# Causal mask as a TensorE product, and the one-hot product and sums of top-k on Pool, in a hybrid attention and expert-retrieval layer

### What does this kernel compute?

```python
# attention (with 512 tokens and n_top = 8 blocks the selected branch is full causal attention, and so is the window)
p = softmax(where(k_pos <= q_pos, q @ k.T * scale, NEG_INF));  o = p @ v

# expert retrieval, per token and head
sc = einsum('thcd,hcnd->thcn', q, subkeys)               # two lists of 128 scores
sv, si = top_k(sc, 16)                                   # values and indices of each list
cand = sv[:, :, 0, :, None] + sv[:, :, 1, None, :]       # 16 x 16 candidates
best, bi = top_k(cand, 16)
i1 = take_along_axis(si[:, :, 0], bi // 16)              # "place": which of the 16 indices
i2 = take_along_axis(si[:, :, 1], bi % 16)
eidx = i1 * 128 + i2
gate = softmax(best)
h = einsum('td,tkd->tk', xc, u[eidx]);  a = gate * gelu(h)
y = einsum('tk,tkd->td', a, v[eidx])                     # 128 experts per token
```

### Which lines change?

The causal mask of a score tile is no longer added by VectorE; a second product, of the identity with the mask, is accumulated by TensorE into the same PSUM range. For every head of top-k but the first three of tile 0, `place` is cut in two: VectorE makes the one-hot array, Pool multiplies it by the indices and sums it in four halving steps, and VectorE forms the expert number in `place_end`, a group (four gathers) later; the turn of the indices and their copy move by a group too. `pool_plan` puts Pool's part after the last gather whose slot is free by then. Since `atmp` now holds the one-hot array for longer, later tiles use `att_o` for the scratch that was in `atmp`.

```diff
 def put_topk(put, n, gap, turn=1, out=1):
     h = n // 3
-    put(gap, "dve", ("keys", "cand", "place")[n % 3], h)
+    shared = turn > 1
+    put(gap, "dve", ("keys", "cand", "place_begin" if shared else "place")[n % 3], h)
     if n % 3 == 2:
         put(gap, "dve", "gates", h)
+        if shared:
+            gap += GRP
+            put(gap, "dve", "place_end", h)
         if h % 2:
             put(gap + turn, "pe", "q_turn", h // 2)
             put(gap + out, "dve", "q_out", h // 2)

+def pool_plan():
+    plan = {}
+    for t in range(TILES):
+        for q in range(NQ):
+            for tile, step in INSIDE[t][q]["dve"]:
+                if step[0] == "place_begin":
+                    n = t * NQ + q
+                    while n + 1 < TILES * NQ and slot_at(n + 1)[1] <= t * NQ + q:
+                        n += 1
+                    plan.setdefault(n, []).append((tile, step[1]))
+    return plan

@@ Pool, after the issue of gather n
+                    for _, _ in picks.get(n, ()):
+                        count += 1
+                        pool.wait_ge(place_begun, count)
+                        oh = onehot.rearrange("p c k j -> p (c k) j")
+                        nc.gpsimd.tensor_tensor(onehot, onehot, sif[:].unsqueeze(2).to_broadcast([P, 2, TOPK, TOPK]),
+                                                ALU.mult).then_inc(onehot_out, 1)
+                        for k, width in enumerate((8, 4, 2, 1)):
+                            pool.wait_ge(onehot_out, 4 * (count - 1) + k + 1)
+                            nc.gpsimd.tensor_tensor(oh[:, :, 0:width], oh[:, :, 0:width], oh[:, :, width:2 * width],
+                                                    ALU.add).then_inc(picked if width == 1 else onehot_out, 1)

@@ TensorE, scores
                 nc.tensor.matmul(wide[:, use % 2, 0:(t + 1) * P], qT[rows, j, t * P:(t + 1) * P],
-                                 kT[rows, b, 0:(t + 1) * P], start=True, stop=True).then_inc(wide_full[use % 2], 1)
+                                 kT[rows, b, 0:(t + 1) * P], start=True, stop=False, skip_group_check=True)
+                nc.tensor.matmul(wide[:, use % 2, t * P:(t + 1) * P], ident[:], causal[:], start=False, stop=True,
+                                 skip_group_check=True).then_inc(wide_full[use % 2], 1)

@@ VectorE, branch_out, att_norm, norm2: scratch atmp -> spare(t)
+            def spare(t):
+                return att_o if t else atmp[:]

@@ VectorE, row_max
-                own = wide[:, use % 2, t * P:(t + 1) * P]
-                then(v.tensor_tensor(own, own, causal[:], ALU.add))

@@ VectorE, place (kept whole for the first three heads of tile 0)
+            def place_begin(t, h):
+                place_parts()                       # sif, bhl
+                begun[0] += 1
+                one_hot().then_inc(place_begun, 1)  # bhlf, onehot = (bhlf == iota16)
+                dve.wait_ge(place_begun, begun[0])
+
+            def place_end(t, h):
+                begun[1] += 1
+                dve.wait_ge(picked, begun[1])
+                place_sum(t, h, onehot[:, :, :, 0])
```

More of the change, by code:

```diff
@@ L692, in layer @@
         place_ready = sem("place_ready")
+        place_begun = sem("place_begun")
+        onehot_out = sem("onehot_out")
+        picked = sem("picked")
         gates_ready = sem("gates_ready")
@@ L823, in _ @@
                     nc.gpsimd.tensor_tensor(sqsum, sqsum, sqc[:, c % 2, :], ALU.add).then_inc(sq_added, 1)
+            picks, count = pool_plan(), 0
             for t in range(TILES):
@@ L1555, in branch_out @@
                 then(v.tensor_tensor(coef[:], coef[:], sig[:, t, 1 + b, :], ALU.mult))
-                then(v.tensor_tensor(atmp[:, :].rearrange("p (h d) -> p h d", h=HEADS),
+                tmp = spare(t)
+                then(v.tensor_tensor(tmp.rearrange("p (h d) -> p h d", h=HEADS),
                                      of.rearrange("p (h d) -> p h d", h=HEADS), bcast(coef[:], HD),
                                      ALU.mult))
-                v.tensor_tensor(attn[:], attn[:], atmp[:], ALU.add).then_inc(att_free, 1)
+                v.tensor_tensor(attn[:], attn[:], tmp, ALU.add).then_inc(att_free, 1)
                 dve.wait_ge(att_free, 2 * t + b + 1)
@@ L1605, in candidates, with place_parts @@
                 v.tensor_scalar(bdiff[:], best[:], best[:, 0:1], None, ALU.subtract).then_inc(bdiff_ready, 1)
-            def place(t, h):
+            def place_parts():
                 mark(v.tensor_copy(sif[:], si[:]))
@@ L1611, in place, with one_hot, place_sum @@
                 then(v.tensor_scalar(bhl[:, 1, :], bi[:], 15, None, ALU.bitwise_and))
+            def one_hot():
                 then(v.tensor_copy(bhlf[:], bhl[:]))
[L1613 to L1618, removed]
+                return v.tensor_tensor(onehot.rearrange("p c k j -> p (c k) j"),
+                                       bcast(bhlf[:, :, :].rearrange("p c k -> p (c k)"), TOPK),
+                                       iota16[:].unsqueeze(1).to_broadcast([P, 2 * TOPK, TOPK]), ALU.is_equal)
+            def place_sum(t, h, ij):
                 v.scalar_tensor_tensor(idxp[:, h // 2 % 2, h % 2 * TOPK:(h % 2 + 1) * TOPK], ij[:, 0, :], float(P),
@@ L1621, in place @@
                 dve.wait_ge(place_ready, t * PH + h + 1)
+            def place(t, h):
+                place_parts()
+                then(one_hot())
+                then(v.tensor_tensor(onehot, onehot, sif[:].unsqueeze(2).to_broadcast([P, 2, TOPK, TOPK]),
+                                     ALU.mult))
+                then(v.tensor_reduce(ij[:, :, :].rearrange("p c k -> p (c k)"),
+                                     onehot.rearrange("p c k j -> p (c k) j"), AX_X, ALU.add))
+                place_sum(t, h, ij)
+            begun = [0, 0]
+            def place_begin(t, h):
+                place_parts()
+                begun[0] += 1
[5 more added lines that the diff above has]
+                place_sum(t, h, onehot[:, :, :, 0])
             def gates(t, h):
@@ L1683, in step @@
                 elif name == "att_norm":
-                    then(v.tensor_tensor_reduce(atmp[:], attn[:], attn[:], 1.0 / 512, 0.0, ALU.mult, ALU.add,
+                    then(v.tensor_tensor_reduce(spare(t), attn[:], attn[:], 1.0 / 512, 0.0, ALU.mult, ALU.add,
                                                 stat[:, 0:1]))
@@ L1712, in step @@
                         h1 = xh[:, t, half * 512:(half + 1) * 512]
-                        then(v.tensor_tensor_reduce(atmp[:], h1, h1, 1.0 / D, 0.0, ALU.mult, ALU.add,
+                        then(v.tensor_tensor_reduce(spare(t), h1, h1, 1.0 / D, 0.0, ALU.mult, ALU.add,
                                                     stat[:, half:half + 1]))
@@ L1741, in step @@
                     place(t, i)
+                elif name == "place_begin":
+                    place_begin(t, i)
+                elif name == "place_end":
+                    place_end(t, i)
                 elif name == "gates":
```

### Where does the old version spend its time?

The page is one execution under the profiler, slowest core; times in us unless marked ns, Lnnn a source line. Parts: engine busy times, 40 slices in busy tenths (PEclk is TensorE's granted clock), DMA queues, the critical chain, the costliest instruction groups (busy, mean ns, idle before and its releaser), DMA issues.

```text
span 1619.9 us, 18903 instructions
## 1 busy us (share of the span) xinstructions
PE 1232.8 (76%) x6076; PEld 661.4 (41%) x6076; DVE 1164.7 (72%) x3213; ACT 381.1 (24%) x1115; POOL 491.4 (30%) x539
## 2 busy tenths in 40 slices
PE   5999967877777678788776787887777767777664
PEld 5867653444334234444343343444333323332221
DVE  5235687776887787877977778788877777777555
ACT  4213221122312122222122132233121211111110
POOL 1000012332333323333333333333333333333331
PEclk9999987987888788888798778899787776777777
DMA  6342269997999999999999999999999999999995
GB/s 246 99 144 104 104 215 399 396 379 313 420 412 424 423 423 409 401 412 365 421 416 423 423 421 382 380 424 409 415 424 424 423 423 423 423 423 417 416 423 230
DMA packets 89296, 593.48 MB, mean 366 GB/s; under 512 B 10480, under 2 KB 11120, under 8 KB 23280
## 3 DMA queue, kind: packets, MB, share of 16 engines
q0 software_dynamic: 73728, 536.90, 80.3%
q1 hardware_dynamic: 15472, 55.38, 9.3%
HBM read 589.10 MB, written 2.10 MB: 365 GB/s over the span
## 4 chain that ended last, share of the span: by engine, by line
PE 38%; DVE 25%; DMA 23%; issue 10%; POOL 2%; ACT 2%; SPq 0%; POOLq 0%; DVEq 0%; ACTq 0%
DMA ring<-uv_dram,idxq 17%; PE acc L1345 7%; DVE ring L1754 7%; PE wide L1314 6%; DMA w_out_sb<-uv_dram,idxq 5%; PE att_ps L1364 4%; PE acc L1099 4%; PE turn L1364 4%; PE wide L1099 3%; PE wide L1294 3%; POOL ring L836 2%; PE wide L1213 2%; PE wide L1080 1%; DVE w_out_sb L1754 1%; DVE si L1586 1%
## 5 line engine op out<-in xcount | busy, mean ns | idle before, releaser
L836 POOL DMA_INDIRECT ring<-uv_dram,idxq x416 | 391.8, 942 | 755.0 <-PE acc L1345 611.8
L1364 PE MATMUL turn<-xcat,sel 128*128 128x512 f32 x512 | 226.6, 530 | 242.0 <-DVE ph L1754 226.6
L1345 PE MATMUL acc<-ring 128*32 128x512 f32 x1664 | 320.6, 763 | 15.7 <-DVE ring L1772 15.7
L1754 DVE CUSTOM_DVE_ANT_0 ring<-ring,att_ps 128x1024 f32<-128x1024 f32 x208 | 253.4, 1218 | 98.0 <-DMA ring<-uv_dram,idxq 69.5
L1754 DVE CUSTOM_DVE_ANT_0 ring<-ring,turn 128x1024 f32<-128x1024 f32 x208 | 253.2, 1217 | 67.5 <-DMA ring<-uv_dram,idxq 41.1
L1364 PE MATMUL att_ps<-xcat,sel 128*128 128x512 f32 x512 | 232.7, 543 | 75.5 <-DVE ph L1754 74.8
L1364 PEld LDWEIGHTS turn<-xcat,sel 128*128 128x128 f32 x512 | 93.3, 227 | 419.3 <-DVE ph L1754 371.7
L1035 ACT ACTIVATE sel<-block_cols,one_row 128x128 fp32r<-128x128 f32 x512 | 194.5, 394 | 292.8 <-PE turn L1364 225.6
L1364 PEld LDWEIGHTS att_ps<-xcat,sel 128*128 128x128 f32 x512 | 99.6, 238 | 170.4 <-DVE ph L1754 143.3
L836 POOL DMA_INDIRECT w_out_sb<-uv_dram,idxq x96 | 91.1, 948 | 171.9 <-PE acc L1345 142.8
L1345 PEld LDWEIGHTS acc<-ring 128*32 128x32 f32 x1664 | 62.1, 131 | 154.0 <-issue 104.3
(11 more groups left out here) (254 smaller groups left out, 1602.0 us busy)
## 6 DMA issues: line engine op xcount, KB each, us to landing
stream<-wq_dram SPq DMA_DIRECT2D x52, 512.0 KB, 8.3
stream<-wpack_dram SPq DMA_DIRECT2D x30, 512.0 KB, 4.2
ring<-uv_dram,idxq POOLq DMA_INDIRECT x416, 12.4
w_out_sb<-w_out_dram SPq DMA_DIRECT2D x2, 2048.0 KB, 7.6
xh<-x_dram SPq DMA_DIRECT2D x4, 512.0 KB, 6.6
out_dram<-xn SPq DMA_DIRECT2D x4, 512.0 KB, 11.7
w_out_sb<-uv_dram,idxq POOLq DMA_INDIRECT x96, 12.1
subk<-subk_dram SPq DMA_DIRECT2D x1, 1024.0 KB, 9.0
```

The source lines that it names most:

```text
L836: nc.gpsimd.indirect_dma_start(out=slot(n, slice(0, 2 * D)), out_offset=None, in_=A["uv"], in_offset=bass.IndirectOffsetOnAxis(ap=idxq[:, ...
L1345: ins = nc.tensor.matmul(acc[32 * j:32 * j + 32, half, :], zbuf[:, at:at + 32], slot(n, slice(D + half * 512, D + (half + 1) * 512)), star ...
L1364: ins = nc.tensor.matmul(xb[n % 2][:, half, :], sel[:, n % SELS, :], xcat[:, j // 2, half * 512:(half + 1) * 512], start=True, stop=True)
L1754: v.tensor_tensor_reduce(u, u, xb[n % 2][:, :, :].rearrange("p a d -> p (a d)"), 1.0, 0.0, ALU.mult, ALU.add, ph[:, group % 2, j:j + 1]).t ...
```

### How fast was the old version?

| | value |
|---|---|
| time, median of 3 | 1615.84 us (1613.91 to 1622.33) |
| profiled execution: its time, its span | 1621.66 us, 1619.9 us |
| PE busy | 1232.8 us (76%) |
| DVE busy | 1164.7 us (72%) |
| ACT busy | 381.1 us (24%) |
| POOL busy | 491.4 us (30%) |
| moved by DMA | 593.48 MB, mean 366 GB/s |
| mean granted clock of TensorE | 0.834 of full |
| chain that ended last | PE 38%, DVE 25%, DMA 23%, issue 10% |

### Did it help?

Change in run time: +0.75%.

With the change the kernel takes 1628.42 us (median of 11, 1624.24 to 1647.97), against 1620.63 us before (median of 11, 1613.41 to 1622.71). The ratio is 1.0075, 95% interval 1.0052 to 1.0098: slower, by about 12 us. The ratio is estimated from all runs and is not the quotient of the two medians, which is 1.0048, or 7.8 us; two long executions (1643.21 and 1647.97 us) pull it up. The profiled execution was the longest of the 11 (1647.97 us), so its lengths serve for where time goes, and not for how much. The mean granted clock of TensorE was 0.839 to 0.857 in these executions and 0.834 in the profile before, so a lower clock is not what separates the two kernels.

What follows compares the result with a forecast made beforehand. The prediction took the gathers to bound the kernel from about 400 us on. Its sum was 1615.8 + 4 (tile 0's masks) - 12 (lighter vector engine) = 1608 us, with Pool's part hidden; range 1594 to 1622.

Steps and rivals of the forecast that it cites:

- What bounds: the gathers, with 46 us of shortfall as the ceiling: From first gather to last full slice: shortfalls against 424 GB/s cap any gain at 46 us, 20 of it before 405 us.
- A lighter vector engine brings 12 us: Starved gather slices: removing 20 us of mask additions and 40 us of products and sums returns a quarter to a third.
- Plus 4 us for tile 0's masks: Before the first gather, TensorE nearly always busy: 16 mask products of 0.2 to 0.3 us lie on the path.
- Pool needs 3 us a head and is hidden: Top-k heads: product 1.28 us, sums 1.2 us, plus handoffs, in an engine busy 14 of 40 us; should be hidden.
- The vector engine may wait about 1 us for it per head: Top-k heads moved to Pool: possible vector engine wait for Pool's result, about 1 us per head, not in the sum.
- The rival named for slower: Starved stretches set by TensorE and values-to-next-issue: nothing returns, Pool waits add a few us, 1624 us; slower by over 0.5%: 0.12.

### Why was the prediction wrong?

The prediction was 1608 us (1594 to 1622), with slower at 0.12; the kernel became 0.75% slower (ratio 1.0075, 1.0052 to 1.0098), some 12 us. The main cause: with Pool's part in the place that the change gives it, the vector engine stands still for Pool's sums in 26 of the 29 heads that were moved, 64.2 us in all in the profiled execution. Moving only the operation that waits two gathers later, which leaves 0.9 us of that wait, brought the ratio to 1.0009; doing Pool's part one group of gathers earlier brought it to 0.9990. The wait is worth 1.0075 - 1.0009 = 0.66%, 11 us; with the two intervals this can be 6 to 16 us. Of the 20 us between the forecast and 1628.42 us, 5 us are no step of the argument: the sum started from 1615.8 us, the median of three runs, and the median of eleven is 1620.63 us.

- **What bounds: the gathers, with 46 us of shortfall as the ceiling. Right, and one-sided.** The shortfall is what the full fortieths of the span behind the first gather move less than at 424 GB/s, as time. It was 46 us before, 38 with only the mask moved to TensorE, 32 with the whole change and Pool's part one group early, and 64 in the profile after, which is that of the longest execution. In all eight profiles the span is the date of the first gather plus the shortfall plus 1341 to 1343 us, so it was the right thing to count. But it was read only as the room for gain. A stream kept full by ten slots can also be starved more, and the same count then shows a loss. An estimate from these numbers: an execution of the whole change of median length (a span of about 1626.7 us, first gather at 238.4 to 239.9 us) had a shortfall of about 46 us, as much as before. The wait had taken back the relief, and the late start stood alone.
- **A lighter vector engine brings 12 us. Right in its mechanism, somewhat too high.** With the mask alone the first gather came 7 us later and the total was equal (1.0010, 0.9994 to 1.0026), so the rest gained some 5 us. With Pool's part early, and so without the wait, the total was 0.1% below before in spite of a start 7.1 us later: about 9 us. The relief was also smaller than the 60 us that were removed, as 26 us of held operations (below) stood against it.
- **Plus 4 us for tile 0's masks. Right in its place, mis-sized.** It was 7.0 us with the mask alone (231.5 to 238.5 us) and 8.4 in the profile after. The products were costed alone, and they also parted two scores that had run side by side: 0.42 us for a pair of scores became 1.66 us with a mask behind each, and 1.06 us with both masks behind the pair. In that last form the first gather came 2.6 us later than before, so 4.4 of the 7.0 us were the parting. The Trainium skill has the rule ("TensorE: Matmul & The Clock Gate", Part 3: Packing small matmuls): products on different row groups run concurrently. The trace agrees, with four instructions in 0.42 us against two in 0.41 us. The other 1.4 us of the profile after fall on a stretch of 32 products that took 5.45 in place of 3.82 us while the granted clock was 0.83 between 210 and 220 us; with the mask alone it was 1.00 there.
- **Pool needs 3 us a head and is hidden. The size right, the conclusion wrong: this is the step that failed.** Pool took 3.1 us. Its place, behind the four issues that a group allows, was read as a free one because Pool has idle time (busy 14 of 40 us), and it is the latest place there is. Pool can issue only when the slots are free, which comes after the gelu and after TensorE's products; the four issues take 1.24 us each; and only then its part begins, 6.7 us after the one-hot array in one head of the profile after. There the vector engine came to the reading operation 9.1 us after it had written the array, and Pool ended at 10.1 us; in 12 of the heads the wait was about 4 us. The dates had to be compared, not the shares of busy time.
- **"The vector engine may wait about 1 us for it per head" was named and left out of the sum.** It was 64.2 / 29 = 2.2 us. At 1 us and 29 heads it would already have been 29 us taken from the 60 removed, half of the relief from which the gain was worked out. Of the 64 us most was slack that had been spent on waiting for landings: with Pool's part early the vector engine waited 176 us for landings, with the whole change 93 us. In the profiled execution the 64 us went with a shortfall 18 us larger than before; over all runs the wait cost 11 us, and not 64.
- **The rival named for slower** (TensorE and the way to the next issue set the starved stretches, so nothing returns) is not what happened: the mask's relief did return. Only its last clause, waits for Pool, was right, and it deserved to be a rival of its own.
- **A cost that the prediction did not name: held operations.** While Pool's product of two arrays ran, the gelu's small operations, which read two arrays in SBUF, took up to 1.9 us instead of 0.16, 26.5 us in all; with Pool's part early the gelu was free, and the operation that forms the gates was held in its place, 33.2 us in place of 7.5. The Trainium skill has the contention ("SBUF — State Buffer", Who interferes with whom): a vector instruction with two SBUF inputs contends with a Pool instruction that reads SBUF, and the later one blocks until the first ends. On the end the trace agrees: an operation that normally takes 0.16 us ended at 1053.74 us, when Pool's product (to 1053.70) did, and in all 14 heads with a held gelu it ended 0.03 to 0.07 us behind the product. On which was first the records do not agree: this operation's began at 1052.02 us, 0.40 us ahead of the product's, and it was the one held. The dot product, with one SBUF input, kept its 1218 ns, with Pool's part early also beside Pool's sums. But held time was not the main cost: with 30 us of it in the gelu and no wait the kernel stood at 1.0009 (0.9991 to 1.0028), with 26 us of it in the gates and no wait at 0.9990 (0.9974 to 1.0006), and with the gates held as long and a wait of 64 us, the result being read at once, at 1.0203 (1.0182 to 1.0223). No run had Pool's part without held operations, so their price stays open.

### What carries over to other kernels?

When work is handed to an idle engine, compare two times on one clock: when it can begin there, in that engine's order, plus its length, and when the result is read. A busy share of 30% says nothing if the gap in which the work is put lies behind the engine's own waits; here one group earlier in Pool's order, or two gathers later in the reader's, returned nearly the whole loss. In a stream kept alive by a ring of slots, a wait of the consumer first eats its slack and then the stream, so price it by what the full slices lose, in both directions. Before an operation is called free again, look at every operation beside the moved work: here the held time left the gelu and reappeared in the gates.

### What did the runs show of the hardware?

- Pool's elementwise product of two fp32 arrays took 1283 ns for 512 elements in each partition, the vector engine's 692 ns; four halving steps (256, 128, 64 and 32 elements) took 455 ns on average.
- A vector operation of 4 elements in each partition, 161 ns in the median, took up to 1945 ns beside Pool's array operations when both its inputs were in SBUF. The gates' operation (16 elements, multiplied by one value for each partition) took 1150 ns in the median in place of 234 when it ran beside Pool's product.
- Two fp32 scores of 128 columns on 64 rows each, on opposite halves of the array, took 0.42 us together, and 0.41 us for one when another product stood behind each.
- In eight profiles of this kernel and its variants the span was the date of the first gather, plus the shortfall against 424 GB/s, plus 1341 to 1343 us. A first gather 7 us later (only the mask moved) left the total equal: the shortfall fell by 8 us.
